# The prologue of a one-core decoder step: modulation weights in eight column blocks, applied in four rounds

## The edit

The eight loads become blocks of 1024 rows x 256 columns, each complete by itself, shift and scale by turns. After a pair of blocks, two row blocks of h can be made; there are four such rounds. The first load of job 0's weights goes ahead of all, the second behind the fifth block. The bias is turned once and goes into all of bank 7 with one matmul, to which the turned blocks are added. The splits of pieces 0 and 1 go from ScalarE and GpSimd to VectorE. `first_job` is spread among the rounds, up to k = 5. The load of the larger part of the tables is issued behind the last block's copy.

```diff
+MODS = [(0, 0), (2, 0), (0, 1), (2, 1), (1, 0), (3, 0), (1, 1), (3, 1)]
...
-    for c, e in ((0, 0), (2, 0), (1, 1), (3, 1)):
-        LOADS.extend(("ada", c, h) for h in range(2))
-        if c >= 2:
-            LOADS.append(("w", 0, e))
+    LOADS.append(("w", 0, 0))
+    for i, (c, e) in enumerate(MODS):
+        LOADS.append(("ada", c, e))
+        if i == 4:
+            LOADS.append(("w", 0, 1))
...
-MOD_BANK = {0: 5, 2: 6, 1: 4, 3: 5}
-X_BANK = (0, 1, 2, 3, 6, 4, 5, 7)
-ADA_SLOT = {0: (0, 1), 2: (2, 3), 1: (6, 7), 3: (0, 1)}
-H_ORDER = [0, 1, 2, 3, 4, 5, KT, 6, 7]
+X_BANK = (0, 1, 5, 6, 5, 6, 5, 6)
+ADA_SLOT = dict(zip(MODS, (0, 1, 2, 3, 0, 1, 6, 7)))
+H_ORDER = [0, 1, 2, 3, 4, 5, 6, KT, 7]
...
+                elif kind == "ada" and x < 4:
+                    at = 512 * x + 256 * e
+                    sp.dma_start(st[:, :].rearrange("p (k n) -> p k n", k=KT),
+                                 a["w_ada"][0][:, at:at + 256].rearrange("(k p) n -> p k n", p=P))\
+                        .then_inc(loaded[s], 16)
...
             pe.wait_ge(in_small, 48)
             pe.transpose(bank[6][:, 0:8], ng8, ident[0:8, 0:8])
-            pe.transpose(bank[6][:, 8:40], pe32, ident[0:32, 0:32]).then_inc(c_turned, 1)
-            def bias(c, out):
-                mm(out[0:32, :], tb("brow", 6)[:, 32 * c:32 * c + 32], bada[:, :], start=True, stop=False,
+            pe.transpose(bank[6][:, 8:40], pe32, ident[0:32, 0:32])
+            pe.transpose(bank[6][:, 40:64], bada, ident[0:24, 0:24]).then_inc(c_turned, 1)
+            def bias():
+                mm(bank[7][:, 0:256], bada, spread(ident[0:24, 0:2 * KT], 2, 16), start=True, stop=False,
                    skip_group_check=True)
-            def modulation(c, e, out, alone):
-                if e == 0 and alone:
-                    bias(c, out)
+            def block(i):
+                c, e = MODS[i]
+                arrived(pe, ("ada", c, e))
+                if i:
+                    pe.wait_ge(mod_copied, i)
+                w = staged(("ada", c, e))[:, :].rearrange("p (k n) -> p k n", k=KT)
+                at = 256 * (c // 2)
+                for k in range(KT):
+                    r = 32 * (k % 4)
+                    last = mm(bank[4][r:r + 32, at:at + 256], cT[:, k, :], w[:, k, :], start=(k < 4), stop=(k >= 4),
+                              skip_group_check=True)
+                last.then_inc(mod_done, 1)
+            def modulation(c, e, out):
                 arrived(pe, ("ada", c, e))
                 w = staged(("ada", c, e))[:, :].rearrange("p (k n) -> p k n", k=4)
                 for k in range(4):
                     last = mm(out[32 * k:32 * k + 32, :], cT[:, 4 * e + k, :], w[:, k, :],
-                              start=(k > 0 if e == 0 else alone), stop=(alone or e == 1), skip_group_check=True)
+                              start=True, stop=True, skip_group_check=True)
                 return last
             def turn_x(k):
+                if k >= 4:
+                    pe.wait_ge(h_made, k - 1)
                 for t in range(4):
                     last = pe.transpose(bank[X_BANK[k]][:, P * t:P * t + P], xs[:, t, P * k:P * k + P], ident)
                 last.then_inc(x_turned, 1)
-            def turn_first_half(t):
+            def turn_first(t):
                 pe.wait_ge(xn_made, t + 1)
-                for k in range(4):
-                    last = pe.transpose(bank[k][:, P * t:P * t + P], xs[:, t, P * k:P * k + P], ident)
+                for k in range(2):
+                    last = pe.transpose(bank[X_BANK[k]][:, P * t:P * t + P], xs[:, t, P * k:P * k + P], ident)
                     if t == 3:
                         last.then_inc(x_turned, 1)
             pe.wait_ge(cT_made, 1)
             pe.wait_ge(small_made, 1)
-            def turn_mod(w, half):
-                pe.wait_ge(mod_copied, 2 * half + w + 1)
-                if half and not w:
-                    pe.wait_ge(ab_made, 1)
-                for k in range(4 * half, 4 * half + 4):
-                    last = mm(bank[7][:, 16 * (w * KT + k):16 * (w * KT + k) + 9],
-                              mod[:, D * w + P * k:D * w + P * k + P], tb("gsel"), start=True, stop=True)
-                if w:
-                    last.then_inc(ab_done, 1)
-            def first_job(k):
+            def turn_mod(j):
+                if j:
+                    pe.wait_ge(ab_made, j)
+                pe.wait_ge(mod_copied, 2 * j + 2)
+                for w in range(2):
+                    for k in (2 * j, 2 * j + 1):
+                        last = mm(bank[7][:, 16 * (w * KT + k):16 * (w * KT + k) + 9],
+                                  mod[:, D * w + P * k:D * w + P * k + P], tb("gsel"), start=False, stop=True,
+                                  skip_group_check=True)
+                last.then_inc(ab_done, 1)
+            def first_job(k, tiles):
                 n, i = k // 2, k % 2
                 _, _, w = piece(n)
-                if not i:
-                    pe.wait_ge(lo_made, n + 1)
+                pe.wait_ge(lo_made, n + 1)
                 pe.wait_ge(h_lo, H_ORDER.index(k) + 1)
-                for t in range(4):
-                    if not k:
-                        pe.wait_ge(h_made, H_ORDER.index(t) + 1)
+                for t in tiles:
+                    if not k and t == 1:
+                        pe.wait_ge(h_made, 2)
                     last = three(bank[t][:, 0:w], [x[:, k, P * t:P * t + P] for x in hT],
                                  [w_part(x, n, w)[:, i * w:i * w + w] for x in range(2)], k == 0, k == KT - 1)
                     if k == KT - 1 and t < 3:
                         last.then_inc(t_done, 1)
-                if i:
+                if i and 3 in tiles:
                     last.then_inc(piece_used, 1)
-            for c in (0, 2, 1):
-                bias(c, bank[MOD_BANK[c]])
-            modulation(0, 0, bank[5], False).then_inc(pe_freed, 1)
-            modulation(0, 1, bank[5], False).then_inc(mod_done, 1)
+            block(0)
+            block(1)
             for t in range(4):
-                turn_first_half(t)
-            modulation(2, 0, bank[6], False).then_inc(pe_freed, 1)
-            turn_mod(0, 0)
-            bias(3, bank[MOD_BANK[3]])
-            modulation(2, 1, bank[6], False).then_inc(mod_done, 1)
+                turn_first(t)
             pe.wait_ge(xn_made, NT)
             for k in range(KT):
                 last = pe.transpose(bank[7][:, 256 + NS * k:256 + NS * k + NS], xs[0:NS, 4, P * k:P * k + P],
                                     ident[0:NS, 0:NS])
             last.then_inc(xs_turned, 1)
-            turn_mod(1, 0)
+            bias()
+            turn_mod(0)
+            turn_x(2)
+            turn_x(3)
+            block(2)
+            first_job(0, (0, 2, 3, 1))
+            block(3)
+            first_job(1, (0, 1))
+            turn_mod(1)
+            first_job(1, (2, 3))
+            block(4)
             turn_x(4)
-            modulation(1, 0, bank[4], False).then_inc(pe_freed, 1)
-            first_job(0)
-            modulation(1, 1, bank[4], False).then_inc(mod_done, 1)
-            modulation(3, 0, bank[5], False).then_inc(pe_freed, 1)
-            modulation(3, 1, bank[5], False).then_inc(mod_done, 1)
-            first_job(1)
-            turn_mod(0, 1)
             turn_x(5)
-            turn_mod(1, 1)
+            first_job(2, range(4))
+            block(5)
+            first_job(3, (0, 1))
+            turn_mod(2)
+            first_job(3, (2, 3))
+            block(6)
             turn_x(6)
-            first_job(2)
-            first_job(3)
+            first_job(4, range(4))
+            block(7)
+            turn_x(7)
+            first_job(5, (0, 1))
+            turn_mod(3)
+            first_job(5, (2, 3))
             def samples(job, e):
...
+            told[id(hi_made)] = 2
             copy_mod(0)
             copy_mod(1)
-            split_hi(0)
-            split_hi(1)
-            for i in range(4):
-                h_high(i)
+            h_high(0)
+            h_high(1)
             copy_mod(2)
             copy_mod(3)
+            h_high(2)
+            h_high(3)
             split_hi(2)
+            copy_mod(4)
+            copy_mod(5)
             h_high(4)
             h_high(5)
             split_hi(3)
-            for i in range(6, KT + 1):
-                h_high(i)
+            copy_mod(6)
+            copy_mod(7)
+            act.dma_start(tab[:, TAB_A:NTAB], a["tables"][:, TAB_A:NTAB]).then_inc(in_tab2, 16)
+            act.dma_start(w2[:, :, :], a["cmp_w2"][0].rearrange("s p d -> p s d")).then_inc(in_w2, 16)
+            h_high(6)
+            h_high(KT)
+            h_high(7)
...
+            for n in range(2):
+                (dst, src, hi), = split_views(n, 1)
+                arrived(dve, piece(n)[0])
+                cp(hi, src).then_inc(*tell(hi_made))
+                own()
```

(117 more changed lines are left out.)

17 lines of the change are left out of this document (1 added, 16 removed).

## What the kernel has to compute

```python
def ada_norm(x, c, norm_g, w_ada, b_ada):
    mod = jax.nn.silu(c) @ w_ada + b_ada
    shift, scale, gate = jnp.split(mod, 3, axis=-1)
    h = rms_norm(x, norm_g) * (1.0 + scale[:, None, :]) + shift[:, None, :]
    return h, gate

# in_projection, then attention, gates, output projection
... = jnp.split(h @ w_in, cuts, axis=-1)
```

## Where the time went without the edit

| | |
|---|---|
| Time, median of 3 (lowest to highest) | 606.21 us (606.16 to 606.89) |
| The profiled execution's own time | 608.25 us |
| Its span | 605.6 us |
| TensorE matmul (PE) busy | 574.4 us, 95% |
| VectorE (DVE) busy | 400.9 us, 66% |
| ScalarE (ACT) busy | 277.7 us, 46% |
| GpSimd (POOL) busy | 151.6 us, 25% |
| Chain that ended last, share of PE | 69% |
| Chain that ended last, share of DVE | 15% |

### Its profile

The page is one execution under the profiler, slowest core; times in us unless marked ns, Lnnn a source line. Parts: engine busy times, 40 slices in busy tenths (PEclk is TensorE's granted clock), DMA queues, the critical chain, the costliest instruction groups (busy, mean ns, idle before and its releaser), DMA issues.

```text
span 605.6 us, 12108 instructions
## 1 busy us (share of the span) xinstructions
PE 574.4 (95%) x4470; PEld 469.6 (78%) x4470; DVE 400.9 (66%) x926; ACT 277.7 (46%) x604; POOL 151.6 (25%) x196
## 2 busy tenths in 40 slices
PE   4999999988999999999999999999999999999995
PEld 1488785765775987786776768998999999998784
DVE  0454126969879546887866764888676787857963
ACT  6242236043221435766657653455735454533443
POOL 1226450360350437553653440000000000000130
PEclk9899999999899989999999999999999999999998
DMA  8991731331442355001301305531424315085012
GB/s 313 384 350 24 267 138 59 119 79 52 149 121 85 103 159 159 2 1 32 110 2 40 102 1 140 145 104 32 146 65 139 71 57 153 1 296 166 0 37 112
DMA packets 52426, 68.39 MB, mean 113 GB/s; under 512 B 5089, under 2 KB 34969, under 8 KB 52208
## 3 DMA queue, kind: packets, MB, share of 16 engines
q1 hardware_dynamic: 49744, 56.85, 30.9%
q10 hardware_dynamic: 1808, 6.34, 3.0%
q0 software_dynamic: 816, 4.43, 1.8%
HBM read 63.02 MB, written 6.66 MB: 115 GB/s over the span
## 4 chain that ended last, share of the span: by engine, by line
PE 69%; DVE 15%; ACT 5%; issue 4%; SPq 3%; DMA 2%; POOL 1%; DVEq 0%; ACTq 0%; POOLq 0%
PE psum L1030 8%; PE psum L1248 8%; PE psum L1032 7%; PE psum L1031 7%; PE psum L1309 6%; PE psum L1571 5%; PE psum L1539 5%; PE psum L1494 5%; PE psum L1409 3%; PE psum L1056 2%; PE psum L1164 2%; DVE tab L2447 2%; SPq L826 2%; DVE w_lo L2123 2%; DVE w_lo L2127 1%
## 5 line engine op out<-in xcount | busy, mean ns | idle before, releaser
L940 POOL TENSOR_TENSOR w_lo<-stage,w_hi 128x1024 fp32r<-128x1024 f32 (+2 forms) x22 | 44.2, 2010 | 107.7 <-ACT w_hi L1717 107.7
L1717 ACT ACTIVATE w_hi<-stage 128x1024 fp32r<-128x1024 f32 (+2 forms) x38 | 37.0, 974 | 73.4 <-PE psum L1032 38.4
L1030 PE MATMUL psum<-w_hi,hT_hi 128*128 128x512 f32 (+3 forms) x192 | 69.7, 363 | 0.3 <-issue 0.3
L1031 PE MATMUL psum<-w_hi,hT_lo 128*128 128x512 f32 (+3 forms) x192 | 67.5, 351 | 0.0
L1032 PE MATMUL psum<-w_lo,hT_hi 128*128 128x512 f32 (+3 forms) x192 | 67.4, 351 | 0.0
L1021 POOL TENSOR_TENSOR y<-y,final_g 128x512 f32<-128x512 f32 (+1 forms) x5 | 7.8, 1584 | 211.4 <-ACT merged L2010 211.4
L1890 ACT ACTIVATE prob<-psum,softmax_stats 128x384 f32<-128x384 f32 (+2 forms) x96 | 49.4, 528 | 7.8 <-DVE softmax_stats L2324 7.7
L1001 POOL TENSOR_SCALAR prob<-prob,softmax_stats,gates 128x384 f32<-128x384 f32 (+2 forms) x64 | 38.8, 621 | 24.2 <-DVE softmax_stats L2371 24.1
L1030 PEld LDWEIGHTS psum<-w_hi,hT_hi 128*128 128x128 f32 x192 | 37.4, 195 | 9.4 <-issue 3.3
L2324 DVE CUSTOM_DVE_ANT_0 psum<-psum,tab 128x128 f32<-128x128 f32 (+5 forms) x78 | 34.5, 490 | 12.6 <-PE psum L1494 8.5
L1032 PEld LDWEIGHTS psum<-w_lo,hT_hi 128*128 128x128 f32 x192 | 37.3, 194 | 4.4
(11 more groups left out here) (386 smaller groups left out, 1526.7 us busy)
## 6 DMA issues: line engine op xcount, KB each, us to landing
stage<-in_w_in SPq DMA_DIRECT2D x10, 1024.0 KB, 5.7
stage<-in_w_ada SPq DMA_DIRECT2D x8, 1024.0 KB, 10.0
stage<-in_w_in SPq DMA_DIRECT2D x10, 512.0 KB, 5.9
tab<-in_w_in SPq DMA_DIRECT2D x4, 1024.0 KB, 5.6
staging<-in_x_prompt ACTq DMA_DIRECT2D x4, 512.0 KB, 5.5
cached<-in_cache_nsa_kv SPq DMA_DIRECT2D x32, 64.0 KB, 2.3
stage<-in_cache_nsa_kv SPq DMA_DIRECT2D x16, 128.0 KB, 2.2
stage<-in_state_nsa_win_kv SPq DMA_DIRECT2D x2, 1024.0 KB, 6.6
```

What stands on the lines that cost most here:

```text
L940: last = pool.tensor_tensor(dst, src, hi.bitcast(F32), ALU.subtract)
L1030: mm(out, left[0], right[0], start=first, stop=False, skip_group_check=True)
L1031: mm(out, left[1], right[0], start=False, stop=False, skip_group_check=True)
L1717: last = A(dst, src, ACT.Copy)
```

## A guess before measuring

The prediction took loads to bound the first 33 us and TensorE the time from there to job 1 at 54.28 us. With job 1 at about 49 us, 606.2 less 4.6 gave 601.6 us, range 599.0 to 605.0.

## Measured

Run time went up by 0.88%.

The changed kernel took 610.87 us, median of 7 runs (609.92 to 615.38), against 606.34 us (606.15 to 607.75) for the kernel before on the same chip: a ratio of 1.0088 over all executions (that of the two medians is 1.0075), 95% interval 1.0062 to 1.0115. It is 0.9% slower, where 0.8% faster was forecast.

What follows compares the result with a forecast made beforehand.

Steps and rivals of the forecast that it cites:

- The loads bind the first 33 us: Start of the kernel: DMA moves about 385 GB/s without a break and bounds it; the first round would need fewer bytes.
- First scale at about 20 us: First round: 5 MB landed at about 15.5 us, first scale complete at about 20 us, 6.4 us earlier.
- the granted clock of 0.74 between 20 and 30 us: TensorE's clock in the early rounds: with more work there, a reason to take off a little, along with 1 KB rows.
- From the first scale to job 1, 29 us: Rounds before job 1: old 27.9 us, two more blocks at some 0.95 each, four shorter turns; job 1 at about 49 us.
- The loads allow it: End of the eight loads: last block lands at about 33 to 35 us, with some 11 us of round four's chain following.
- The shift keeps to the end: After job 1 starts: TensorE is the chain and weights wait for buffers, not DMA, so the earlier start should last.
- The strongest way to the other side: Start: loads at some 300 GB/s, chains exposed, job 1 at 55 us or later, 607.5 us; slower by over 0.2% given 0.08.

Runs made afterwards that it cites:

- the reordered runs: Changed kernel with second blocks, turnings and sample rows moved ahead of products, in all or only the later rounds, most with idle matmuls: ratios 0.9992 to 1.0050.
- the last run: Changed kernel with block 7, last turning and sample rows moved ahead of products, copy of block 6 earlier, 15 and 4 idle matmuls: 605.30 us, ratio 0.9992.

## Review

### Why the prediction was wrong

The forecast was 601.6 us, 0.8% faster; the change is 0.9% slower (ratio 1.0088, and 1.0097 when it was run again). The main cause: the first product of job 0 starts only 2.4 us earlier (27.04 instead of 29.48 us), while TensorE needs 8.0 us more from there to job 1 (32.76 instead of 24.80). About half of the 8.0 us is work that the kernel before had done ahead of its first product and that now stands between the products (modulation, turning and transposes, 4.05 us with some short waits in it). The other half is the chain of each short round laid open: 2.6 us of waits for the low part of h, and 1.3 us at the lower clock behind the last of them. Job 1 starts at 59.80 instead of 54.28 us.

Where the 8.0 us lie, by the distances between starts in the two traces, from the first product to job 1:

| TensorE's time | before | after | difference |
|---|---|---|---|
| eight products | 16.02 | 16.56 | +0.54 |
| modulation matmuls (3 of 8 loads before, 5 of 8 blocks after) | 2.71 | 5.01 | +2.30 |
| turning the modulation (two turns, three rounds) | 1.62 | 2.41 | +0.79 |
| transposes of x, with waits behind them (three row blocks before, four after) | 1.21 | 2.17 | +0.96 |
| sample rows of job 0 | 2.23 | 3.03 | +0.80 |
| sample rows of job 1 | 1.01 | 1.01 | 0 |
| waits for the low part of h | 0 | 2.57 | +2.57 |
| sum | 24.80 | 32.76 | +7.96 |

The product of k = 6 alone, behind the wait of 2.11 us, takes 2.44 instead of some 1.95 us; with the 0.80 of the sample rows that is the 1.3 us at the lower clock.

Point by point:

- *The loads bind the first 33 us, so that fewer bytes ahead of the first scale bring it forward.* For the first product the runs do not show it. In the kernel before, TensorE waits for no load: bias matmuls fill the time from 9 to 14.4 us, and from there its own work follows without a gap up to 29 us. With loads slowed by rows of 1 KB, 348 instead of 385 GB/s, its first product starts at 29.50 us instead of 29.48. Only its last modulation moves with the loads (from about 34 to 36.96 us).
- *First scale at about 20 us.* It was 23.8. The second block was expected in place by 15.5 us, and TensorE had to wait for it until 17.9: the sum divided the bytes by the full rate of 385 GB/s, while the mean over the start was about 330 (5.1 MB from 2.5 to 17.9 us). Wide rows give back 0.2 us of this at the second block (17.68). Then TensorE ran at half speed: two blocks at 1.93 instead of 1.07 us, eight transposes at 1.97 instead of 1.09. It had idled for 6.4 us ahead of the first block; the three bias matmuls that used to fill that wait had gone with the change, and with them the 16 transposes of the kernel before had run at full speed (1.97 us). Idle matmuls put there brought the full speed back and job 1 forward by 1.3 us. The forecast took the granted clock of 0.74 between 20 and 30 us for something to allow a little for; it did not ask what would keep TensorE busy ahead of the first block.
- *From the first scale to job 1, 29 us.* This is the step that failed: it took 36.0 (23.78 to 59.80). The forecast started from the old 27.9 us, in which there were few holes, and added two blocks at 0.95 us, with four shorter turns instead of two. That sum alone gives 29.8 us before the turns, and not 29. The two blocks were right: three of eight loads were multiplied behind the first product before, five of eight blocks now, for 2.30 us. What it put at nothing is the chain: block, copy, turning, AB, h, high part and low part of four short rounds must each be hidden behind products that are there in time. TensorE waited 1.18 us before the first product and 2.57 us after it, lost 1.3 us on the clock behind the last wait, and the turns and the transposes cost 1.75 us more. Two runs show the parts. With half of every block left out, the five blocks behind the first product became 2.15 us shorter, and about 1.3 us of that reached job 1; the rest went into longer waits on the chain. With the eighth block, the last turning and the sample rows each moved ahead of the product that stood in front of them, ScalarE's copy of the seventh block moved ahead of a split, and 15 and 4 idle matmuls on the waits for the first two blocks, job 1 came at 55.8 us and the time was 605.3 us, ratio 0.9992 (0.9966 to 1.0017).
- *The loads allow it.* In the changed kernel they did. The last two blocks were in place at about 36 and 39 us, later than the expected 33 to 35, but TensorE reached them only at 40.8 and 44.9. With rows of 2 KB again the part between first product and job 1 did not change (32.73 us). The narrow rows do slow the loads, 348 instead of 385 GB/s; in the kernel before, where the last modulation then waits for its loads (0.65 and 1.96 us), the same narrow rows put job 1 off by 4.1 us (58.38).
- *The shift keeps to the end.* Right in kind: 5.5 us at job 1 and 0.88% of 606, 5.3 us, in the time.
- *The strongest way to the other side* was taken to be loads at 300 GB/s with the rounds' chains exposed, job 1 at 55 us or later. The exposed chains came, with loads at 348 GB/s; with loads at 385 again the part from the first product to job 1 was the same.

The Trainium skill bears on the slow start. "TensorE: Matmul & The Clock Gate", section "HAM oscillation — how this bites in real kernels", tells of a kernel whose work on TensorE between two loads is shorter than the wait for the next load, so that the clock is at half speed again behind every such wait. The trace agrees: a block of 1.07 us at full speed took 1.93 us behind a wait of 6.42, and 1.07 again once the wait was filled. TensorE had hardly worked ahead of that wait, so this is a clock that had not come up; one that fell is seen behind the wait of 2.11 us, where 0.62 was granted for 4 us.

What stays open: why the clock stays low for a different time in each execution (full speed was back at about 22 us in two executions of the changed kernel, at 29 to 31 in two others with the same start), and the wait of 0.2 to 1.5 us in the sample rows of the reordered runs that has no releaser in the profile. No run put the splits of the first two pieces of weights back from VectorE to ScalarE and GpSimd; in the trace VectorE is done with them at 14.5 us and idle for 5.26 us ahead of the first AB, so that they are not seen to hold the start. The order of a run that would be faster than both was not found; from the last run, 1.5 us at job 1 were still missing to the kernel before.

### What to carry to other kernels

Splitting a stage finer to start the next one sooner moves some of its work from ahead of the first dependent product to behind it, where the engine is full: count for each piece on which side it stands, before and after, and charge what changes sides (here 4.05 us, against a first product that started 2.4 us earlier). Then walk through each short round's chain across the engines and ask what product hides it (here 2.6 us stayed open, and 1.3 us of low clock came behind them). And when an operation that filled a wait goes, look at what TensorE's clock does behind that wait: here idle matmuls in its place brought job 1 forward by 1.3 us, but if they outlast the wait they cost it back (15 and 4 of them, with a mended order: second block at 18.4 us, first product at 25.7; 24 and 5: 20.3 and 27.6). Before all that, ask what holds the first product: with the loads alone slowed by a tenth it stood where it was (29.50 against 29.48 us), so they did not.

### What the runs showed of the hardware

The stage from 15 to 20 us of the changed kernel (busy time by engine, then granted clock, DMA share, GB/s):

```profile
15.00:20.00 5.00, 4.01 (x33) 1.46 (x34) 3.71 (x7) 0.48 (x2) 0.00 (x0) 1.00 1.09 348
```

The granted clock reads 1.00, and blocks take 1.93 us in it; with the wait filled by idle matmuls the same blocks take 1.07 us at the same reading. At the start of these traces the durations tell the clock, and its row does not. The Trainium skill warns in "TensorE: Matmul & The Clock Gate", section "Seeing it yourself", that a trace's records of clock events have been seen to be unreliable on trn2. The trace agrees, by the 1.93 us beside the reading of 1.00.

Rows of 1 KB instead of 2 KB brought the loads from 385 to 348 GB/s, in both kernels. The Trainium skill, "DMA: Bandwidth & Descriptors", section "Why small descriptors are slow (HBM only)", names a fixed cost of about 3 cycles for each packet, with 32 bytes a cycle. An estimate from that page, with one packet for each row, is 35/32 against 67/64 cycles for the same bytes, 4.5% more time; the runs show 10.6%, and the measurement decides.

The same instructions from job 1 to the end took between 545.7 and 551.9 us in fourteen traces of kernels that differ only ahead of it, broadly in step with the mean granted clock of the execution: 551.9 at 0.981, 551.3 at 0.985, 549.3 at 0.989, 548.4 at 0.992, 546.7 and 545.7 at 0.998. It is not a strict order: 551.2 us came at 0.989, and 548.4 at 0.997 too. A change of 5 us in a prologue can be hidden or doubled by this in a single execution, which is why job 1's start was read and not the span.
